# Output stage of a hybrid decoder step: column groups, a square root, and a later start of the sample's bulk loads

## Chip, cores and metric

The kernel runs on one core of one Trainium2 chip. The metric is the device time of one execution in microseconds (us). All data are float32 unless a tile is said to be bf16. Engines are named as in the profile: PE is TensorE (PEld its weight loads), DVE is VectorE, ACT is ScalarE, POOL is GpSimd, SP is SyncE, which here only issues transfers.

## What is computed

One layer of a decoder over 2048 prompt tokens and 8 sample tokens (one new token for each of 8 sequences with a past). After the input projection, the recurrence and the attention, the part that matters here is this, for every token:

```python
def mixer_output(hg_o, zg, att_o, hg_norm_g_l, w_out_l, dtype):
    ...
    cat = jnp.concatenate([hn, att_o.reshape(B, T, ATT_WIDTH)], axis=-1).astype(dtype)
    return cat @ w_out_l                       # 1024 x 1024

xp = xp + mixer_output(...)                    # the residual, prompt; xs likewise for the sample
h = rmsnorm(xp, norm_ffn_g)                    # x * rsqrt(mean(x*x) + eps) * g
lg = h @ w_rg ; le = h @ w_re                  # router: best of 8 groups, best two of its 8 experts
gates = p_grp * softmax(the two best)          # two exponentials per token here
```

Then 64 experts run over the tokens that chose them, and a last RMSNorm makes the outputs. For the sample tokens the stage also computes their attention over the caches and their recurrence step, from 2 MB loads of the state, of keys and of values.

## The kernel before

The program is a row of blocks: input projection and recurrence, prompt attention, **output projection and routing** (`project_out_and_route`, from L1194; called "the output stage" below), experts, and the final combination. Only the output stage is touched.

It works on 17 tiles n of 128 rows: 0 to 15 are the prompt, 16 (`LAST`) holds the 8 sample rows. Each engine has its own program, written out by hand, and they meet at semaphores; within an engine the order of the text is the order of the work. One pass n of the loops does:

- **TensorE** (L1464 on): `project(n, 0)`, the first half (512 columns) of the tile's projection: eight matmuls of `catT` against `w_out` into `o_ps[0]` (L1409); `turn_rows(n-1)`, the transposes of the normalised rows `h2` of the tile before (L1433), for which it waits for ScalarE; ranks and a table of earlier tiles; `turn_att(n+1)`; `project(n, 1)`; `take_logits(n-1)` (L1442), the router's matmuls, for which it waits for DVE's drains. A matmul of float32 data shows as two instructions in the trace.
- **DVE** (L1809 on): `add_input(n, 0)` adds the projection to the residual `xr` (L1719); `drains(n-1)` copies the transposed rows out of PSUM (L1674); table and ranks; `put_att(n+1)` (L1712); `merge(n+2)`, the merging of the three attention patterns, which waits for the loads `parts` of that tile (L1683 on) and for ScalarE's `shares` (L1689); `add_input(n, 1)`; `merge_end(n+2)` (L1706); `mean` (L1828); `routing(n-1)` (L1604 to L1636); `refine_rsqrt`, which improves a guess of the inverse root and gives `rstd` (L99 to L105); `routing_end(n-1)` (L1641 to L1646), which waits for both exponentials of `gates(n-1)`; and `sample_piece(n)`, a share of the sample's own work, among it in passes 1 to 6 a product with the keys and its sum (L1743, L1745) and in passes 3 and 4 the new state (L1734).
- **ScalarE** (L1550 on): `shares(n+2)` (one exponential, L1539); the sum of squares (L1557); the guess of the inverse root by a logarithm and an exponential (L92, L94, each behind an ACT_TABLE_LOAD of its own); `gates(n-1)` (two exponentials, L1543 and L1546); `h2` (L1565), which waits for `rstd(n)`; in passes 1 and 2 also 32 scalings for the sample's state (L1573).
- **SP** loads `parts`, `catT` and the inputs two tiles ahead and stores results; `load_parts(2)` waits for the merged attention of tile 0.
- **POOL** issues the sample's loads: two small ones at once, then, when tile 0's `parts` and `catT` have landed, the state, the values for the state, four more and two small stores (L1376 to L1383), the rest later as buffers come free.

The sample tile goes the same way as a prompt tile: in pass 15 DVE puts its 8 columns per chunk into `catT` (L1793, L1795), and TensorE runs all 16 matmuls of 128x128 weights by 512 columns on it, though only 8 of the 128 columns hold tokens. At its end the stage counts the tokens per expert, and only then can the experts start.

Two places that the prediction's steps touch, on ScalarE and on DVE:

```python
guess_rsqrt(nc, act, guess[:], mean[:], logged, n + 1, guessed)      # L1559, ScalarE
if n:
    gates(n - 1)
act.wait_ge(rstd_ready, n + 1)
...
dve.wait_ge(group_exp_ready, m + 1)                                  # L1639, DVE, routing_end(m)
dve.wait_ge(ratio_ready, m + 1)
```

Of the kernel before, what the change touches and what calls it, by code (L numbers as in the profile page):

```python
# [11 lines left out]
ALU = mybir.AluOpType  # L12
ACT = mybir.ActivationFunctionType
# [3 lines left out]
P = 128  # L17
# [4 lines left out]
NS = 8  # L22
# [1171 lines left out]
def project_out_and_route(nc, A, S, O, R, W):  # L1194

    with ExitStack() as ctx:
# [50 lines left out]
        probsT = sb("s_probsT", [P, 4, NS, GROUP])  # L1247
        picked = sb("s_picked", [P, 2, ATW])
        cat = sb("s_cat", [NS, D])
        s_junk = sb("s_junk", [NS, HGD])  # L1250
        o_sum, o_mean, o_guess, o_tmp, o_rstd = (sb(n, [NS, HGH]) for n in ("so_sum", "so_mean", "so_guess", "so_tmp", "so_rstd"))

# [40 lines left out]
            sem(n + "3") for n in ("pv_done", "picked_ready", "att_filled", "cat_ready", "catT_filled", "catT_ready"))  # L1293
        o_filled, o_squared, o_mean_ready, o_log, o_guessed, o_steps, o_rstd_ready, hn_steps = (
            sem(n + "3") for n in ("so_filled", "so_squared", "so_mean_ready", "so_log", "so_guessed", "so_steps", "so_rstd_ready", "shn_steps"))
        block = ctx.enter_context(nc.Block())
        LAST = TILES

# [71 lines left out]
        @block.gpsimd  # L1370
        def _(pool):
            pool.dma_start(cols[:], S["sample_cols"]).then_inc(cols_in, 16)
            pool.dma_start(gate_row[:], sample(SG)).then_inc(gate_in, 16)
            pool.wait_ge(parts_in[0], 16)
            pool.wait_ge(cat_in[0], 16)
            pool.dma_start(state, A["state_hgrn"][0].rearrange("b h k v -> k b h v")).then_inc(state_in, 16)  # L1376
            pool.dma_start(ring[1], everywhere(SV)).then_inc(wide_in, 16)
            pool.dma_start(own_q[:], sample(SAQ).rearrange("b (h e) -> b h e", e=ATD)).then_inc(picks_in, 16)
            pool.dma_start(own_k[:], sample(SAK).rearrange("b (h e) -> b h e", e=ATD)).then_inc(picks_in, 16)
            pool.dma_start(aq_wide, everywhere(SAQ)).then_inc(aq_in, 16)  # L1380
            pool.dma_start(ring[0], window(A["cache_attn_k"], DILATIONS[0])).then_inc(keys_in[0], 16)
            pool.dma_start(A["new_k_sample"][:, WIN - 1, :], sample(SAK)).then_inc(stored, 16)
            pool.dma_start(A["new_v_sample"][:, WIN - 1, :], sample(SAV)).then_inc(stored, 16)  # L1383

            pool.wait_ge(score_ready, 2)
            pool.dma_start(ring[0], window(A["cache_attn_k"], DILATIONS[1])).then_inc(keys_in[1], 16)
            pool.wait_ge(state_done, 2)
            pool.dma_start(A["new_hgrn_sample"].rearrange("b h k v -> k b h v"), state).then_inc(state_stored, 16)
            pool.dma_start(ring[1], window(A["cache_attn_k"], DILATIONS[2])).then_inc(keys_in[2], 16)
            pool.wait_ge(score_ready, 4)  # L1390
            pool.dma_start(ring[0], window(A["cache_attn_v"], DILATIONS[0])).then_inc(values_in[0], 16)
            pool.wait_ge(score_ready, 6)
            pool.dma_start(av_row, sample(SAV).unsqueeze(0)).then_inc(av_in, 16)
            pool.dma_start(ring[1], window(A["cache_attn_v"], DILATIONS[1])).then_inc(values_in[1], 16)
            pool.wait_ge(pv_done, 1)
            pool.dma_start(ring[0], window(A["cache_attn_v"], DILATIONS[2])).then_inc(values_in[2], 16)
            pool.wait_ge(stored, 32)

        @block.tensor
        def _(pe):  # L1400
# [6 lines left out]
            def terms(n, half, of):  # L1407
# [2 lines left out]
                                            start=(c == 0), stop=(c == KT - 1))  # L1410
                return last

            def project(n, half):
                u = n % 2
                if half == 0:
                    if n < TILES:
                        pe.wait_ge(cat_in[u], 16 * (n // 2) + 16)
                        pe.wait_ge(attT_ready, n + 1)
                    else:
                        pe.wait_ge(catT_ready, 2)  # L1420
                if n:
                    pe.wait_ge(x1_ready, 2 * n - 1 + half)
                terms(n, half, range(KT) if n else range(HGH, KT)).then_inc(o_done, 1)
# [111 lines left out]
        @block.scalar  # L1535
        def _(act):
            def shares(n):
                act.wait_ge(rise_ready, n + 1)
                nc.scalar.activation(share_of[:], rise[:], ACT.Exp).then_inc(share_ready, 1)  # L1539

            def gates(m):
                act.wait_ge(neg_ready, m + 1)
                nc.scalar.activation(group_exp[:], logits[:, 0:GROUPS], ACT.Exp, bias=neg_top[:], accum_out=group_sum[:])\  # L1543
                  .then_inc(group_exp_ready, 1)
                act.wait_ge(behind_ready, m + 1)
                nc.scalar.activation(ratio[:], behind[:], ACT.Exp).then_inc(ratio_ready, 1)  # L1546

            shares(0)
            shares(1)
            for n in range(NT):  # L1550
                u = n % 2
                if n + 2 < TILES:
                    shares(n + 2)
                act.wait_ge(x1_ready, 2 * n + 2)
                if n:
                    act.wait_ge(rstd_ready, n)
                nc.scalar.activation(junk[:], xr[u][:], ACT.Square, accum_out=square_sum[:]).then_inc(squared, 1)  # L1557
                act.wait_ge(mean_ready, n + 1)
                guess_rsqrt(nc, act, guess[:], mean[:], logged, n + 1, guessed)  # L1559
                if n:  # L1560
                    gates(n - 1)
                act.wait_ge(rstd_ready, n + 1)
                if n >= 2:
                    act.wait_ge(h_stored[u], 16 * (n // 2))
                nc.scalar.activation(h2[:, u, :].rearrange("p (t q) -> p t q", t=KT), xr[u][:].rearrange("p (q t) -> p t q", t=KT),  # L1565
                                     ACT.Copy, scale=rstd[:]).then_inc(h2_ready, 1)
                if n in (1, 2):
                    act.wait_ge(cols_in, 16)
                    act.wait_ge((state_in, wide_in)[n - 1], 16)
                    of = (state, ring[1].rearrange("p b (h e) -> p b h e", h=HGH))[n - 1]  # L1570
                    for b in range(NS):
                        for h in range(HGH):
                            last = nc.scalar.activation(of[:, b, h, :], of[:, b, h, :], ACT.Copy, scale=cols[:, 3 - n, h, b:b + 1])  # L1573
                    last.then_inc(state_steps, 1)
                if n == 6:
                    act.wait_ge(o_filled, 1)
                    for h in range(HGH):
                        if h:
                            act.wait_ge(o_squared, h)
                        nc.scalar.activation(s_junk[:], s_ps[1][0:NS, h * HGD:(h + 1) * HGD], ACT.Square, accum_out=o_sum[:, h:h + 1])\  # L1580
                          .then_inc(o_squared, 1)
                if n == 7:
                    act.wait_ge(o_mean_ready, 1)
                    guess_rsqrt(nc, act, o_guess[:], o_mean[:], o_log, 1, o_guessed)
                if n == 8:
                    act.wait_ge(peak_steps, 2)
                    nc.scalar.activation(probs[:, 0:3 * P], s_ps[0][0:NH, 0:3 * P], ACT.Exp, scale=-1.0, bias=peak[:]).then_inc(exp_done, 1)
                    nc.scalar.activation(probs[:, 3 * P:3 * P + 1], new_score[:], ACT.Exp, scale=-1.0, bias=peak[:]).then_inc(exp_done, 1)
            gates(LAST)

        @block.vector
        def _(dve):
# [128 lines left out]
            def sample_piece(n):  # L1721
# [67 lines left out]
                if n == 15:  # L1789
                    dve.wait_ge(catT_filled, 1)  # L1790
                    dve.wait_ge(o_done, 2 * TILES - 2)
                    turned = s_ps[1][:, 0:KT * NS].rearrange("p (c b) -> p c b", c=KT)
                    nc.vector.tensor_tensor(catT[0][:, 0:HGH, 0:NS], turned[:, 0:HGH, :],  # L1793
                                            head_gain[:].unsqueeze(2).broadcast_to([P, HGH, NS]), ALU.mult).then_inc(catT_ready, 1)
                    nc.vector.tensor_copy(catT[0][:, HGH:, 0:NS], turned[:, HGH:, :]).then_inc(catT_ready, 1)  # L1795

            nc.vector.memset(so_far[:, 0, :], 0.0).then_inc(taken_ready, 1)
            nc.vector.tensor_copy(before_bf[:], O["before"][:]).then_inc(taken_ready, 1)
            nc.vector.memset(ones_bf[:], 1.0)
            nc.vector.memset(ones[:], 1.0)  # L1800
            nc.vector.memset(table[:], 0.0)
            nc.vector.memset(q_diag[:], 0.0).then_inc(diag_ready, 1)
            nc.vector.memset(probsT[:], 0.0).then_inc(probsT_ready, 1)
            merge(0)
# [2 lines left out]
            merge(1)  # L1807
            merge_end(1)
            for n in range(NT + 3):  # L1809
                if n < NT:  # L1810
                    add_input(n, 0)
                if 1 <= n <= NT:
# [16 lines left out]
                if 1 <= n <= NT:  # L1829
                    routing(n - 1)  # L1830
                if n < NT:
                    dve.wait_ge(guessed, n + 1)
                    if n:
                        dve.wait_ge(h2_ready, n)
# [600 lines left out]
```

## Time and profile before

| what | value |
|---|---|
| median of 3 runs | 2956.31 us (2950.52 to 2958.31) |
| the profiled execution, device time | 2961.93 us |
| its span, first to last instruction | 2960.1 us |
| busy: TensorE, DVE, ScalarE, POOL | 93%, 67%, 28%, 13% of the span |
| mean granted TensorE clock | 0.960 of full speed |
| output stage, first load to last count | 1346.88 to about 1727.6 us of the span |

Shares are means over the whole span, and the stages have different limits; so the prediction reads the output stage by itself, by windows of the trace that are cut at the end of `rstd` of each tile. In a line of the trace, `out<-in` are the program's names with buffer numbers left out, and brackets give how long the engine sat idle just before and what ended that. The windows' columns are: stretch and its length, then for each engine busy time and number of instructions, then the granted clock (1.00 is full), the mean busy share of the DMA engines and GB/s.

### The profile page before, as it was taken

The numbers are of one execution on the slowest core, as the hardware profiler recorded it, in microseconds if no ns is written. First come the engines' busy times: TensorE is split into PE (matmuls) and PEld (weight loads), VectorE is DVE, ScalarE is ACT, GpSimd is POOL, SyncE is SP. The second block draws the span as 40 slices with busy tenths as digits, with TensorE's granted clock in tenths as the row PEclk, the third lists the DMA queues.
The fourth block names the chain that finished last, engine by engine and source line by source line (L and its number), as shares of the span: only waits on it lengthen the run. The fifth ranks groups of instructions, "written<-read, shape, count | busy, mean of one in ns | idle before, by whom it ended". The sixth has DMA issues, their size and how long they took to land. (4 is left out here: it accounts for less than half of the span.)

```text
span 2960.1 us, 47840 instructions
## 1 busy us (share of the span) xinstructions
PE 2747.5 (93%) x17665; PEld 1470.8 (50%) x17665; DVE 1978.6 (67%) x4067; ACT 834.9 (28%) x1765; POOL 393.6 (13%) x532
## 2 busy tenths in 40 slices
PE   8999999999999899997899959999999999999950
PEld 4555555555555488884455424444444444444420
DVE  5777677766777566665987467566566566656649
ACT  2222222222222255562543212222222222222122
POOL 1121111211112004341000000000000000000025
PEclk9999999999999899898999979999999999999975
DMA  8322332223322266547564449999999999999968
GB/s 307 133 82 82 113 120 93 81 81 117 118 91 81 83 187 201 159 140 234 175 219 172 189 157 409 411 407 417 411 408 412 415 411 411 412 411 409 407 238 350
DMA packets 192263, 722.00 MB, mean 244 GB/s; under 512 B 63008, under 2 KB 99888, under 8 KB 166576
## 3 DMA queue, kind: packets, MB, share of 16 engines
q1 hardware_dynamic: 161152, 610.19, 53.7%
q0 software_dynamic: 23568, 85.34, 8.4%
q10 hardware_dynamic: 7456, 25.37, 2.3%
q8 instruction: 47, 0.77, 0.1%
q14 instruction: 40, 0.33, 0.0%
HBM read 616.48 MB, written 171.47 MB: 266 GB/s over the span
## 5 line engine op out<-in xcount | busy, mean ns | idle before, releaser
L386 PE MATMUL z_ps<-w_in,xT 128*128 128x512 f32 x1792 | 790.0, 594 | 2.3 <-DMA w_in<-in_w_in_dram 2.3
L386 PEld LDWEIGHTS z_ps<-w_in,xT 128*128 128x128 f32 x1792 | 333.5, 191 | 379.0 <-issue 379.0
L2049 PE MATMUL a_ps<-w_gate,xT 128*64 128x512 f32 x1024 | 456.0, 598 | 3.4 <-DVE hidden L2149 2.8
L2049 PE MATMUL a_ps<-w_up,xT 128*64 128x512 f32 x1024 | 456.1, 599 | 0.0
L2133 DVE COPY hiddenT<-h_ps 128x384 f32<-128x384 f32 x64 | 35.7, 558 | 375.5 <-PE h_ps L2067 375.5
L2049 PEld LDWEIGHTS a_ps<-w_gate,xT 128*64 128x64 f32 x1024 | 135.7, 137 | 286.9 <-issue 285.9
L1409 PE MATMUL o_ps<-w_out,catT 128*128 128x512 f32 x544 | 249.8, 614 | 13.5 <-DMA catT<-scratch_catT 6.7
L2077 PE MATMUL ya_ps<-w_down,hiddenT 128*64 128x512 f32 x1024 | 235.4, 602 | 1.3 <-ACT y L2006 1.3
L2058 PE MATMUL b_ps<-w_up,xT 128*32 128x256 f32 x2048 | 233.4, 381 | 0.0
L2058 PE MATMUL b_ps<-w_gate,xT 128*32 128x256 f32 x2048 | 233.4, 380 | 0.0
L2145 DVE RECIPROCAL sig_a<-sig_a 64x512 f32<-64x512 f32 x64 | 214.1, 3345 | 2.2
L1070 ACT ACTIVATE probs<-probs,att_rows 128x256 f32<-128x256 f32 (+1 forms) x384 | 143.6, 449 | 119.7 <-DVE att_rows L1104 119.7
L1104 DVE CUSTOM_DVE_ANT_0 probs<-s_ps,masks 128x256 f32<-128x256 f32 (+1 forms) x384 | 115.9, 362 | 89.6 <-PE s_ps L1009 74.2
L1409 PEld LDWEIGHTS o_ps<-w_out,catT 128*128 128x128 f32 x544 | 104.9, 198 | 136.3 <-issue 123.3
L2003 ACT ACTIVATE y<-ya_ps 64x512 f32<-64x512 f32 x128 | 75.8, 592 | 328.8 <-PE yb_ps L2081 327.2
L1045 PE MATMUL ao_ps<-v,probsT 128*128 128x65 f32 x1200 | 155.6, 285 | 4.0 <-DVE probsT L1113 4.0
L1045 PEld LDWEIGHTS ao_ps<-v,probsT 128*128 128x128 f32 x1200 | 145.1, 198 | 25.6 <-issue 22.1
L2058 PEld LDWEIGHTS b_ps<-w_gate,xT 128*32 128x32 f32 x2048 | 114.1, 110 | 84.0
L1984 POOL TENSOR_TENSOR carrier<-still 1x1 f32<-1x1 f32 x66 | 12.1, 183 | 999.8 <-DVE index L2118 999.2
L2077 PEld LDWEIGHTS ya_ps<-w_down,hiddenT 128*64 128x64 f32 x1024 | 68.2, 137 | 138.1 <-issue 136.7
L2049 PEld LDWEIGHTS a_ps<-w_up,xT 128*64 128x64 f32 x1024 | 135.8, 137 | 0.0
L701 DVE TENSOR_REDUCE attn<-masked 128x128 f32<-128x1024 f32 x64 | 122.8, 1919 | 4.6
(370 smaller groups left out, 4120.4 us busy)
## 6 DMA issues: line engine op xcount, KB each, us to landing
w_gate<-in_w_expert_gate_dram SPq DMA_DIRECT2D x64, 2048.0 KB, 9.0
w_up<-in_w_expert_up_dram SPq DMA_DIRECT2D x64, 2048.0 KB, 15.0
w_down<-in_w_expert_down_dram SPq DMA_DIRECT2D x64, 2048.0 KB, 15.9
scratch_y_slots<-y ACTq DMA_DIRECT2D x64, 384.0 KB, 10.5
scratch_y_slots<-blank POOLq DMA_DIRECT2D x6, 2688.0 KB, 15.0
w_in<-in_w_in_dram SPq DMA_DIRECT2D x7, 2048.0 KB, 17.9
scratch_att<-att_rows SPq DMA_DIRECT2D x48, 264.0 KB, 2.2
parts<-scratch_att SPq DMA_DIRECT2D x16, 792.0 KB, 5.6
```

Of the source, the lines that this page charges most:

```text
L386: last = nc.tensor.matmul(z_ps[(u + g) % 2][:], xT[:, u, t, :], w_in[:, t, Z_COLUMN[g]:Z_COLUMN[g] + 512], start=(t == 0), stop=(t == KT - 1))
L701: nc.vector.reduce_sum(attn[:, h % 2, :], masked[:].rearrange("p l t -> p t l"), axis=AX.X)\
L1045: last = nc.tensor.matmul(out, probsT[:, g % 2, a, at:at + P], v1[:, x % V_SLOTS, h, :], start=(j == 0), stop=(j == len(tiles) - 1))
L1070: last = nc.scalar.activation(probs[:, g % 2, a, at], probs[:, g % 2, a, at], ACT.Exp, scale=-1.0, bias=rows[:, k % ROWS_HELD, h, ROW - 1: ...
L1104: last = nc.vector.tensor_tensor_reduce(probs[:, g % 2, a, at], s_ps[g % 2][a][:, at], masks[:, 2 * P - n:], 1.0, FAR, ALU.add, ALU.min, r ...
L1409: last = nc.tensor.matmul(o_ps[half][:], catT[n % 2][:, c, :], w_out[:, c, half * 512:half * 512 + 512], start=(c == 0), stop=(c == KT - 1))
L2003: nc.scalar.activation(y[0:WIDE, u, k * 512:k * 512 + 512], ya_ps[k * WIDE:(k + 1) * WIDE, :], ACT.Copy)\
L2049: last = nc.tensor.matmul(a_ps[k * WIDE:(k + 1) * WIDE, :], xT[:, u, c, 0:WIDE], w[:, u, c, :], start=(c == 0), stop=(c == KT - 1))
L2058: last = nc.tensor.matmul(b_ps[k * REST:(k + 1) * REST, :], xT[:, u, c, WIDE:CAP], w[:, u, c, k % 2 * Q:k % 2 * Q + Q], start=(c == 0), st ...
L2077: nc.tensor.matmul(ya_ps[k * WIDE:(k + 1) * WIDE, :], hiddenT[:, c, 0:WIDE], w_down[:, u, c, k * 512:k * 512 + 512], start=(c == 0), stop= ...
L2133: nc.vector.tensor_copy(hiddenT[:], h_ps[:]).then_inc(hiddenT_ready, 1)
L2145: nc.vector.reciprocal(sig_a[:], sig_a[:]).then_inc(sig_a_steps, 1)
```

## The change

- **Sample tile.** `project(LAST, ·)` no longer runs 8 matmuls of 128 columns per half. The eight chunks of 128 rows are spread over four column groups of 32 columns of the array: group i takes chunks 2i and 2i+1, so that each group holds a quarter of the sum in 32 rows of `o_ps`. DVE copies both halves to SBUF (`quarters`, which lies in the tile `scaled`), and one more matmul per half with a matrix of four stacked identities (`quarter_sum`) adds the quarters. DVE therefore writes `catT` in four pieces instead of two.
- **Square root.** ScalarE's guess is one square root; DVE takes its reciprocal behind `routing(n-1)`. `gates(n-1)` moves behind `h2`.
- **Bulk loads.** POOL waits until the second load into the first `parts` buffer (tile 2's) has landed, instead of tile 0's `parts` and `catT`.

```diff
+        quarter_sum = sb("quarter_sum", [P, GROUP])
+        quarters = scaled[:].rearrange("p k e -> p (k e)")[:, 0:D].rearrange("p (a e) -> p a e", a=2)
...
-            pool.wait_ge(parts_in[0], 16)
-            pool.wait_ge(cat_in[0], 16)
+            pool.wait_ge(parts_in[0], 32)
             pool.dma_start(state, A["state_hgrn"][0].rearrange("b h k v -> k b h v")).then_inc(state_in, 16)
...
+            def project_samples():
+
+                pe.wait_ge(catT_ready, PAIRS)
+                pe.wait_ge(x1_ready, 2 * LAST)
+                for j in range(2):
+                    for half in range(2):
+                        for i in range(4):
+                            of = slice(GROUP * i, GROUP * (i + 1))
+                            last = nc.tensor.matmul(o_ps[half][of, :], catT[0][:, 2 * i + j, of],
+                                                    w_out[:, 2 * i + j, half * 512:half * 512 + 512], start=(j == 0), stop=(j == 1),
+                                                    tile_position=(0, GROUP * i))
+                        if j:
+                            last.then_inc(quarters_done, 1)
+
+            def add_quarters(half):
+                pe.wait_ge(quarters_ready, half + 1)
+                nc.tensor.matmul(o_ps[half][0:GROUP, :], quarter_sum[:], quarters[:, half, :], start=True, stop=True).then_inc(o_done, 1)
+
             def project(n, half):
                 u = n % 2
+                if n == LAST:
+                    if half == 0:
+                        project_samples()
+                    return add_quarters(half)
...
                 act.wait_ge(mean_ready, n + 1)
-                guess_rsqrt(nc, act, guess[:], mean[:], logged, n + 1, guessed)
-                if n:
-                    gates(n - 1)
+                nc.scalar.activation(guess[:], mean[:], ACT.Sqrt).then_inc(logged, 1)
                 act.wait_ge(rstd_ready, n + 1)
                 if n >= 2:
                     act.wait_ge(h_stored[u], 16 * (n // 2))
                 nc.scalar.activation(h2[:, u, :].rearrange("p (t q) -> p t q", t=KT), xr[u][:].rearrange("p (q t) -> p t q", t=KT),
                                      ACT.Copy, scale=rstd[:]).then_inc(h2_ready, 1)
+                if n:
+                    gates(n - 1)
...
-                    nc.vector.tensor_tensor(catT[0][:, 0:HGH, 0:NS], turned[:, 0:HGH, :],
-                                            head_gain[:].unsqueeze(2).broadcast_to([P, HGH, NS]), ALU.mult).then_inc(catT_ready, 1)
-                    nc.vector.tensor_copy(catT[0][:, HGH:, 0:NS], turned[:, HGH:, :]).then_inc(catT_ready, 1)
+                    for i in range(4):
+                        two, at = slice(2 * i, 2 * i + 2), slice(GROUP * i, GROUP * i + NS)
+                        if i < 2:
+                            nc.vector.tensor_tensor(catT[0][:, two, at], turned[:, two, :],
+                                                    head_gain[:, two].unsqueeze(2).broadcast_to([P, 2, NS]), ALU.mult).then_inc(catT_ready, 1)
+                        else:
+                            nc.vector.tensor_copy(catT[0][:, two, at], turned[:, two, :]).then_inc(catT_ready, 1)
...
+            nc.vector.reduce_sum(quarter_sum[:], ident[:].rearrange("p (i m) -> p m i", i=4), axis=AX.X)
             nc.vector.memset(q_diag[:], 0.0).then_inc(diag_ready, 1)
...
             for n in range(NT + 3):
+                if n == LAST:
+                    for half in range(2):
+                        dve.wait_ge(quarters_done, half + 1)
+                        nc.vector.tensor_copy(quarters[:, half, :], o_ps[half][:]).then_inc(quarters_ready, 1)
                 if n < NT:
                     add_input(n, 0)
...
                     routing(n - 1)
                 if n < NT:
+                    dve.wait_ge(logged, n + 1)
+                    nc.vector.reciprocal(guess[:], guess[:]).then_inc(guessed, 1)
                     dve.wait_ge(guessed, n + 1)
```

## Rows read from the trace of the kernel before

**Rows 1.** Windows of passes 3 to 16: busy PE, PEld, DVE, ACT, POOL.

```profile
1425.65:1446.84 21.19, 18.91 (x64) 10.07 (x64) 18.18 (x57) 16.11 (x43) 0.93 (x1) 0.92 0.74 224
1446.84:1490.13 43.29, 38.29 (x169) 23.85 (x170) 40.74 (x115) 13.77 (x22) 3.47 (x3) 0.88 0.61 215
1490.13:1513.58 23.45, 23.45 (x87) 12.47 (x85) 18.36 (x56) 6.87 (x11) 0.00 (x0) 1.00 0.55 211
1513.58:1533.04 19.46, 18.81 (x71) 9.89 (x69) 18.19 (x57) 8.21 (x19) 1.44 (x2) 1.00 0.74 216
1533.04:1550.88 17.84, 15.93 (x62) 8.85 (x62) 14.58 (x58) 9.83 (x15) 0.00 (x0) 1.00 0.53 181
1550.88:1569.18 18.30, 17.68 (x69) 9.56 (x68) 16.79 (x64) 7.52 (x13) 0.00 (x0) 1.00 0.40 146
1569.18:1587.04 17.86, 17.32 (x88) 8.53 (x88) 14.36 (x58) 6.87 (x11) 0.88 (x1) 1.00 0.44 150
1587.04:1625.60 38.56, 37.95 (x161) 19.43 (x160) 27.64 (x108) 13.74 (x22) 0.00 (x0) 1.00 0.56 192
1625.60:1646.47 20.87, 20.87 (x74) 10.45 (x73) 15.08 (x57) 6.89 (x11) 0.00 (x0) 1.00 0.73 290
1646.47:1682.28 35.81, 31.03 (x125) 17.30 (x123) 18.20 (x89) 13.30 (x20) 0.00 (x0) 0.99 0.48 192
1682.28:1707.52 25.24, 19.36 (x60) 9.93 (x60) 8.75 (x47) 6.64 (x10) 0.00 (x0) 0.84 0.10 42
```

**Rows 2.** Timeline of pass 5, ScalarE and DVE around rstd: start, duration, instruction.

```profile
1488.02 0.28 ACT L1543 ACTIVATE group_exp<-logits,neg_top 128x8 f32<-128x8 f32 x1
...
1488.30 0.19 ACT L1546 ACTIVATE ratio<-behind 128x1 f32<-128x1 f32 x1
...
1489.97 0.16 DVE L105 TENSOR_TENSOR rstd<-guess,tmp 128x1 f32<-128x1 f32 x1
1490.05 0.16 DVE L1641 RECIPROCAL p_group<-group_sum 128x1 f32<-128x1 f32 x1
...
1490.16 2.15 ACT L1565 ACTIVATE h<-xr,rstd 128x1024 f32<-128x1024 f32 x1 [1.68 <-DVE rstd L105]
```

**Rows 3.** Groups by line, ScalarE's table loads: count, busy us, mean ns, idle before.

```profile
L92 ACT ACT_TABLE_LOAD x51 | 65.4, 1283 | 0.9
L94 ACT ACT_TABLE_LOAD x51 | 65.4, 1283 | 0.9
```

**Rows 4.** Start of the stage: timeline, and DMA issues (KB, us to landing).

```profile
1353.27 1.73 POOL L1376 DMA_DIRECT2D w_up<-in_state_hgrn_dram  x1 [4.79 <-DMA parts<-scratch_att]
...
1357.99 0.91 POOL L1381 DMA_DIRECT2D w_gate<-in_cache_attn_k_dram  x1
...
1358.55 7.46 SPq L1314 DMA_DIRECT2D parts<-scratch_att  x2
...
1375.21 0.17 DVE L1683 TENSOR_TENSOR least<-parts 128x8 f32<-128x8 f32 x1 [8.16 <-DMA parts<-scratch_att]
...
1405.59 2.27 DVE L1743 TENSOR_TENSOR w_gate<-w_gate,w_up 128x2048 f32<-128x2048 f32 x1
...
1416.14 0.20 DVE L1689 TENSOR_TENSOR part_den<-share_of,parts 128x24 f32<-128x24 f32 x1 [1.84 <-ACT share_of L1539]
...
w_gate<-in_cache_attn_k_dram POOLq DMA_DIRECT2D x1, 2048.0 KB, 41.0
...
parts<-scratch_att SPq DMA_DIRECT2D x16, 792.0 KB, 5.6
```

**Rows 5.** Timeline: the sample's values (pass 10), the sample tile, its drains.

```profile
1581.66 3.64 PE L1512 MATMUL s_ps<-w_gate,s_probsT 128*32 128x512 f32 x32
...
1683.38 9.66 PE L1409 MATMUL o_ps<-w_out,catT 128*128 128x512 f32 x16 [5.88 <-DVE catT L1795]
...
1693.89 7.11 PE L1409 MATMUL o_ps<-w_out,catT 128*128 128x512 f32 x16
...
1710.97 1.48 DVE L1674 TENSOR_TENSOR h2T<-t_ps,ffn_gain 128x512 f32<-128x512 f32 x2 [2.73 <-PE t_ps L1433]
```

More of the change, by code:

```diff
@@ L1295, in project_out_and_route @@
             sem(n + "3") for n in ("so_filled", "so_squared", "so_mean_ready", "so_log", "so_guessed", "so_steps", "so_rstd_ready", "shn_steps"))
+        quarters_done, quarters_ready = sem("quarters_done"), sem("quarters_ready")
         block = ctx.enter_context(nc.Block())
@@ L1411, in terms @@
                 return last
+            def project_samples():
[13 more added lines that the diff above has]
+                nc.tensor.matmul(o_ps[half][0:GROUP, :], quarter_sum[:], quarters[:, half, :], start=True, stop=True).then_inc(o_done, 1)
             def project(n, half):
                 u = n % 2
+                if n == LAST:
+                    if half == 0:
+                        project_samples()
+                    return add_quarters(half)
                 if half == 0:
[L1416 to L1420, printed above, removed]
+                    pe.wait_ge(cat_in[u], 16 * (n // 2) + 16)
+                    pe.wait_ge(attT_ready, n + 1)
                 if n:
```

## Prediction, made before the changed kernel was run

> **What bounds the kernel now.** I went from the page (TensorE 93% busy over the span, DVE 67%) to the one stage that the diff touches, the output stage, and cut it at the moments when `rstd` of a tile is written (L105), so that a window is one pass n of the loop: it runs from the end of rstd(n-1) to the end of rstd(n). [rows 1] has passes 3 to 16 (4 and 5, 11 and 12, 14 and 15 in one row each). Look there at length against DVE busy. Passes 4 and 5 take 43.29 us for 40.74 us of DVE work: 1.28 us of gaps per pass and no wait, so DVE alone sets their pace, and passes 3 and 7 are nearly the same (18.18 of 21.19, 18.19 of 19.46). These carry the sample's keys and state on DVE. Passes 8 and 10 (17.84 and 17.86) hold some 14.5 us of DVE work; there the pace is set by a ring: the second half of a tile's projection, DVE's input add, merge end, routing and `rstd`, ScalarE's `h2`, TensorE's next transposes. In 6 and 13 TensorE is busy for the whole pass.
>
> Then I read the timeline of one tile [rows 2]. After the last step of `rstd` (starts 1489.97, 0.16 long) DVE goes on at once: L1641, the first step of `routing_end`, starts at 1490.05, because the two exponentials of `gates` (1488.02 and 1488.30) were finished 1.5 us before. The same `rstd` lets ScalarE start `h2` at 1490.16, 2.15 us long. The order of those two things on ScalarE is what the diff turns round.
>
> **The change, part by part.**
>
> *Square root in place of log and exponential, gates behind h2.* Removed on ScalarE, per tile: the second table load (1.28 us) and the second activation (0.20 by the like ones in [rows 2], 0.19 to 0.28). Moved: the two exponentials with their own table load now come after `h2`. The number of loads per tile stays at two; [rows 3] shows that today's pair does cost two. The Trainium skill, ScalarE: Activation LUTs, section Table sets: the hidden batching unit, says that log followed by exponential needs one load, since one set has both, and that exponential and square root lie in different sets. The trace goes against the first half (51 loads at each of the two lines for 51 pairs); for the second half no row here shows the two functions side by side. By the first half the old tiles would have one load less than they show; the stop worked out next hangs on the new load alone, so the sum would be the same.
>
> On DVE, the order is unchanged: `routing_end(n-1)` comes right behind `rstd(n)` and waits for both exponentials. They will end 0.03 (from rstd to h2) + 2.15 (h2) + 1.28 (load) + 0.47 (from the start of the first exponential to the end of the second) = 3.9 us after rstd, 4.0 with a hop, where L1641 today begins 0.08 before rstd's end [rows 2, 3]. So DVE stands still for **4.1 us** in each of 16 tiles. It also gets one reciprocal and one semaphore hop, 0.16 (L1641 is the same operation) and 0.04: **0.2 us**. Behind the waiting DVE stand the sample piece, the next input add, the drains, `put_att` and the next merge; TensorE and SP wait for those.
>
> What that is worth per pass: the new DVE chain is its busy time + 1.28 + 4.3; where it is longer than the pass of today, it is the new pass [rows 1].
> - Pass 3: 23.76 against 21.19, +2.6. Passes 4 and 5: +4.3 each, +8.6.
> - Pass 6: 23.94 against 23.45, +0.5. Pass 7: 23.77 against 19.46, +4.3.
> - Pass 8: 20.16, +2.3. Pass 9: 22.37 against 18.30, +4.1. Pass 10: 19.94, +2.1.
> - Passes 11 and 12: 27.64 + 11.16 = 38.80 against 38.56, +0.2. Pass 13: 20.66 against 20.87, -0.2: TensorE, busy throughout there today, comes in with a lead.
> - Passes 14 and 15 have no merge on DVE (18.20 busy of 35.81), so the wait is covered by idle time; the ring gets only the reciprocal, +0.4 together. If that cover is gone they cost 4.1 each.
>
> Sum **+24.9 us**. If pass 13 and the TensorE part of 11 give nothing back, +26.5; if the waits of TensorE slow it down at its next start, up to 3 more.
>
> *Bulk loads behind tile 2's partial results.* No SP step moves. On GpSimd's queue one wait replaces two, and behind it stand eight loads and stores: state, values for the state, two small ones, the wide query, the first keys, two row stores. Today they start at 1353.27, with tile 0's parts; SP issues the loads of tiles 2 and 3 from 1358.55, and merge(2) then waits 8.16 us, to 1375.21 [rows 4]. With the queues to itself tile 2's load should need about the median of the sixteen, 5.6 us, or a little less, so it lands near 1363.5 and the bulk starts 10 us late. The 8.16 us and, in pass 0, where DVE waits for the guess, the one table load and activation (1.5 less 0.2) are gained: DVE reaches the sample piece of pass 1 some 9.5 + 2 us earlier (TensorE no longer idles before the first transposes), less 4.3: about 1398 instead of 1405.59. But that piece (L1743, 1405.59) reads the keys, the last of the bulk: 41.0 us from issue (1357.99) to landing, so today 1399. Moved by 10 us it is 1409; the first load will not have to share its first 5 us, so I take 1405, with 1399 and 1410 as ends. DVE therefore starts the piece 0.6 us earlier, not 8. Behind it the wait for ScalarE's shares (1.84 us, [rows 4]) is swallowed by DVE's own stop, and the reciprocal costs 0.2: **-2.2 us** at rstd(2), ends -8.2 and +2.8.
>
> *Sample tile in column groups.* The tile's sixteen matmuls are 32 instructions. Now: 16 of them in 9.66 us (behind 5.88 us of idle time) and 16 in 7.11; from the first at 1683.38 to the end of the sixteen at 1701.0 and of the input add behind them it is 18.4 us, with 0.7 for an add that reads 128x512 from PSUM (L1674's two take 1.48) [rows 5]. New: 32 instructions of 128x32 by 128x512 in four groups. The sample's values use exactly that form: 32 in 3.64 us [rows 5], so the groups do run side by side. With the slow start of the 9.66 (2.5 us more than 7.11) I put 6.1 us; the first DVE copy (0.7) lies under the end of it, the second follows (0.7), while TensorE does the first sum (2 instructions at 7.11/16 = 0.44, 1.0 with start and end); then add 0.7, drains 1.3, table and ranks 1.6 as today, and the second add 0.7, whose sum is hidden by them. From the start: 11.6 us. **-6.8 us**, ends -8 (fast start) and -4.
>
> The `catT` that starts it comes behind `routing_end` of pass 15, so it is **4.1 us** late, and four small copies instead of two add 0.2: **+4.3**. TensorE already idles for it, so nothing covers this. The reduction for `quarter_sum` stands before the first merge and lies under the wait for tile 0's parts, which land only shortly before 1353.27; uncovered it would cost at most what L1674's two passes over 128x512, eight times its data, take: 1.5.
>
> *End.* rstd(16): +0.2. `routing_end(15)` (five steps like L1641, 0.8 with hops) now ends 4.8 us behind rstd(16); the drains of the sample tile begin today at 1710.97, 3.45 behind its end at 1707.52 [rows 1, 5]: **+1.35**.
>
> **Sum:** 24.9 - 2.2 - 6.8 + 4.3 + 0.2 + 1.35 = +21.7 us against the profiled execution's 2961.93 us. That execution lies 5.6 us above the median of the three runs (2956.31) and just above their highest; I add the difference to the median: **2978.0 us**. Own range by the ends above, not all at once: 2970 to 2988.
>
> **The rivals.**
> 1. *The stop is hidden (not slower).* If TensorE set the pace of every tile, DVE's 4.1 us would fill idle time and each pass would get 0.2. For it: DVE is idle for 3 to 6 us in passes 8 and 10 to 13 [rows 1]. Against it: not in 4, 5 and 7, and merge, input add and `rstd` stand in series behind the stop. It decides where DVE has over 4.3 us of waits in a pass. Price: passes 3 to 15 +2.6; keys in time by 1398, -9.2; sample tile, catT and end -1.0: -7.6, so 2948.7. 12%.
> 2. *Square root and exponential share a table set,* so no load stands behind h2. Then the stop is 2.8: 1.28 less in eight passes, at catT and at the end, -12.8: 2965. For it: nothing; today's two loads per pair speak for small sets. 8%.
> 3. *The column groups run one after the other,* the change does not do what it says: 32 x 0.44 = 14 instead of 3.64: 2988. Against it the 3.64 us of the same form. 5%.
> 4. *A switch costs more than the load's row.* Were the engine drained at each switch for as long again, ten counted stops would grow by 1.28 us: 2991. In the tile of [rows 2] no such gap is seen: `h2` and the exponentials follow within 0.1 us of what they wait for. The Trainium skill, ScalarE: Activation LUTs, section What ACT_TABLE_LOAD costs, puts 2.66 us on a switch, of which 1.28 is the load, as here, and the rest a drain. 4%.
>
> **How the numbers follow.** The forecast has 71%. A difference of 0.3% (8.9 us) is about what a measurement of this kernel can tell from none: the border lines are 2947.4 and 2965.2. Slower: 65 of the forecast's 71, 2 of rival 2, rivals 3 and 4: 0.76. Same: 5 of the forecast, 5 of rival 1, 6 of rival 2: 0.16. Faster: 7 of rival 1 and 1 from an early landing: 0.08. The range goes from 2952, above rival 1, to 2990, between rivals 3 and 4.
>
> **What would show it.** Right: L1641 idles about 4 us behind ScalarE's L1546 in 16 tiles; passes 4 and 5 last near 26 us each; merge(2) no longer waits for parts, and L1743 of pass 1 waits for the keys; the projection of the sample tile takes under 7 us and TensorE idles near 10 us before it. Wrong: L1641 without a wait, no table load behind h2, passes 8 and 10 still under 18.2 us, or keys landing before 1398.

## The result, and the profile after

The changed kernel takes **2984.05 us** (median of 4 runs, 2980.66 to 2984.81) beside 2954.91 (4 runs, 2950.52 to 2958.31) of the kernel before: a ratio of 1.0097, 95% interval 1.008 to 1.0114. The forecast was 2978.0, the range 2952 to 2990. Its profiled execution is 2984.11 us, 22.2 above that of before. In it the output stage starts 4.2 us earlier (first `catT` load at 1342.69, before at 1346.88) though nothing ahead of it was changed, and what lies behind the sample tile's drains is 1.9 shorter; so from its first load to those drains the stage lost 28.2 us. Below, "from the start" counts from that first load.

The windows of the passes, cut at the ends of rstd as in [rows 1] (length, then busy PE, PEld, DVE, ACT, POOL, the granted clock, DMA share, GB/s):

```profile
1426.30:1450.09 23.79, 17.57 (x65) 9.13 (x64) 18.42 (x56) 16.10 (x42) 0.93 (x1) 1.00 0.70 200
1450.09:1502.08 51.99, 42.94 (x183) 26.04 (x184) 41.24 (x114) 13.52 (x20) 3.47 (x3) 0.87 0.58 202
...
1525.90:1549.68 23.78, 20.14 (x67) 11.27 (x67) 18.42 (x56) 8.09 (x18) 1.44 (x2) 0.86 0.69 199
1549.68:1570.40 20.72, 18.50 (x62) 10.67 (x63) 14.72 (x58) 9.74 (x14) 0.00 (x0) 0.84 0.37 130
1570.40:1593.01 22.61, 19.24 (x72) 9.82 (x70) 16.98 (x65) 7.42 (x12) 0.00 (x0) 1.00 0.34 118
1593.01:1612.66 19.65, 17.44 (x85) 9.79 (x86) 14.32 (x56) 6.75 (x10) 0.88 (x1) 0.91 0.40 136
...
1708.01:1730.11 22.10, 10.97 (x64) 4.55 (x64) 10.42 (x50) 6.53 (x9) 0.00 (x0) 0.73 0.12 48
```

Passes 3, 7, 8, 9 and 10 are 1.8 to 4.3 us longer than in [rows 1], 4 and 5 together 8.7, while DVE's busy time grew by 0.24 in pass 3: DVE waits longer, it does not work more. The last row, pass 16, is 3.1 shorter. Where DVE waits is seen in the timeline of pass 5, beside [rows 2]:

```profile
1501.92 0.16 DVE L105 TENSOR_TENSOR rstd<-guess,tmp 128x1 f32<-128x1 f32 x1
1502.12 2.15 ACT L1584 ACTIVATE h<-xr,rstd 128x1024 f32<-128x1024 f32 x1 [3.77 <-DVE rstd L105]
1504.28 1.28 ACT L1564 ACT_TABLE_LOAD   x1
...
1505.58 0.30 ACT L1564 ACTIVATE group_exp<-logits,neg_top 128x8 f32<-128x8 f32 x1
...
1505.87 0.19 ACT L1567 ACTIVATE ratio<-behind 128x1 f32<-128x1 f32 x1
1506.16 0.16 DVE L1662 RECIPROCAL p_group<-group_sum 128x1 f32<-128x1 f32 x1 [4.08 <-ACT ratio L1567]
```

Read it downward: `h2`, the table load, two exponentials, and only then DVE's first step of `routing_end`, with 4.08 us of idle time ahead of it. Before, that step began 0.08 us before rstd's own end. The waits view counts the same wait over the run (us in total, times, longest):

```profile
DVE p_group L1662 <- ACT ratio L1567: 65.2, 16, 4.1
```

The start of the stage, beside [rows 4]:

```profile
1358.91 1.73 POOL L1378 DMA_DIRECT2D w_up<-in_state_hgrn_dram  x1 [14.62 <-DMA parts<-scratch_att]
...
1362.50 0.16 DVE L1704 TENSOR_TENSOR least<-parts 128x8 f32<-128x8 f32 x1
...
1363.63 0.91 POOL L1383 DMA_DIRECT2D w_gate<-in_cache_attn_k_dram  x1
...
1407.58 2.29 DVE L1764 TENSOR_TENSOR w_gate<-w_gate,w_up 128x2048 f32<-128x2048 f32 x1 [13.98 <-DMA w_gate<-in_cache_attn_k_dram]
```

merge(2) (L1704) no longer waits for its parts: 8.16 us saved. But the bulk starts 16.2 us from the start of the stage (before: 6.4), and DVE gives it all back at the keys' product (L1764): 13.98 us of waiting. The loads in their order in the queue (KB, us from issue to landing):

```profile
w_up<-in_state_hgrn_dram POOLq DMA_DIRECT2D x1, 2048.0 KB, 11.6
w_gate<-scratch_sample POOLq DMA_DIRECT2D x1, 2048.0 KB, 22.8
w_up<-scratch_sample POOLq DMA_DIRECT2D x1, 2048.0 KB, 36.7
w_gate<-in_cache_attn_k_dram POOLq DMA_DIRECT2D x1, 2048.0 KB, 43.8
```

The keys are the last of four loads of 2 MB, and took 43.8 us from issue to landing, where [rows 4] has 41.0.

The sample tile and the drains behind its `rstd`, beside [rows 5]:

```profile
1713.37 5.84 PE L1423 MATMUL o_ps<-w_out,catT 128*32 128x512 f32 x32 [10.35 <-DVE catT L1820]
1718.43 0.69 DVE L1839 COPY scaled<-o_ps 128x512 f32<-128x512 f32 x1 [5.12 <-PE o_ps L1423]
1719.18 1.05 PE L1431 MATMUL o_ps<-scaled,quarter_sum 128*32 128x512 f32 x2
1719.29 0.69 DVE L1839 COPY scaled<-o_ps 128x512 f32<-128x512 f32 x1 [0.17 <-PE o_ps L1423]
...
1721.32 1.04 PE L1431 MATMUL o_ps<-scaled,quarter_sum 128*32 128x512 f32 x2
...
1723.50 0.69 DVE L1740 TENSOR_TENSOR xr<-o_ps,xr 128x512 f32<-128x512 f32 x1
...
1735.02 1.29 DVE L1695 TENSOR_TENSOR h2T<-t_ps,ffn_gain 128x512 f32<-128x512 f32 x2
```

32 instructions side by side in 5.84 us; from the first of them to the end of the second input add 10.8 us, before 18.4. TensorE waits 10.35 us for `catT`, which stands behind a stop of DVE.

### The profile page after: what moved, and what is told of

The parts are those of the page before. It is cut to its first block and busy times, and to the rows that moved or that the text cites. A ratio compares the mean times of both kernels' runs of the same rounds, so it can differ in the third digit from the quotient of the medians.

```text
span 2982.3 us, 47852 instructions
## 1 busy us (share of the span) xinstructions
PE 2739.7 (92%) x17669; PEld 1465.1 (49%) x17669; DVE 1983.1 (66%) x4089; ACT 833.9 (28%) x1748; POOL 376.3 (13%) x532
## 5 line engine op out<-in xcount | busy, mean ns | idle before, releaser
L1411 PE MATMUL o_ps<-w_out,catT 128*128 128x512 f32 x512 | 234.4, 612 | 10.2 <-DMA catT<-scratch_catT 9.3
L1411 PEld LDWEIGHTS o_ps<-w_out,catT 128*128 128x128 f32 x512 | 98.5, 198 | 125.7 <-issue 115.9
```

Source lines behind the costliest of these rows:

```text
L1411: last = nc.tensor.matmul(o_ps[half][:], catT[n % 2][:, c, :], w_out[:, c, half * 512:half * 512 + 512], start=(c == 0), stop=(c == KT - 1))
```

## The experiments

Names in the edits are those of the changed kernel. Whole times of one kernel scatter by 10 to 20 us, so each verdict rests on the median beside runs of the kernel before on the same chip, and on passes inside the trace.

**The yardstick.** The changed kernel, unedited.

> The changed kernel once more, unedited, as the yardstick for the runs beside it on this chip. Every theory expects 2984 us (2980 to 2988). If the whole time of this kernel swings by more than 4 us from chip to chip, edits worth less than that are read from passes within a trace and not from whole times.

2986.61 us (ratio 1.0105, 1.0087 to 1.0124). It stands 2.6 us above the first median. Between rstd(2) and rstd(15) the two traces differ by 0.5 us (282.21 and 281.71).

**Gates back ahead of `h2`.**

```diff
                 nc.scalar.activation(guess[:], mean[:], ACT.Sqrt)...
+                if n:
+                    gates(n - 1)
                 act.wait_ge(rstd_ready, n + 1)
...
                                      ACT.Copy, scale=rstd[:]).then_inc(h2_ready, 1)
-                if n:
-                    gates(n - 1)
```

> Changed kernel, with the two exponentials of gates put back ahead of h2; square root, reciprocal, late bulk loads and column groups stay. Theory (the 4.1 us stop of DVE behind rstd, caused by the place of gates behind h2, is what the change costs): the wait for ratio in routing_end is gone in all 16 tiles, passes 3 to 15 lose 22.3 us (25.1 less 2.6 for the reciprocal), catT comes 4.1 earlier and the end 1.35: -27.8, so 2956 us (2950 to 2962). The late keys stay: rstd(2) is not earlier. Rival (the square root itself costs, by a table load and a reciprocal on the way to rstd, wherever gates stand): at most -6, 2978 or more.

**2953.75 us** (ratio 0.9996, 0.9985 to 1.0007). The theory gave 2956, and the interval leaves out the rival. In the timeline of pass 5 the second table load still stands, but under DVE's routing, and DVE goes straight on:

```profile
1493.87 1.28 ACT L1564 ACT_TABLE_LOAD   x1
...
1495.46 0.18 ACT L1567 ACTIVATE ratio<-behind 128x1 f32<-128x1 f32 x1
1497.61 2.16 ACT L1586 ACTIVATE h<-xr,rstd 128x1024 f32<-128x1024 f32 x1 [1.97 <-DVE rstd L105]
```

Passes 3 to 15 lose 24.7 us (281.71 to 256.98) and pass 16 loses 4.4 (22.10 to 17.73), though this profile is the slowest of twelve executions (2962.30); the DVE-bound passes 4 and 5 are 21.83 each beside 21.65 and 21.64 before, which is the price of the reciprocal, 0.2. So the square root itself is not the loss.

**Gates behind `h2`, without a table load there.** The kernel before with that one move: its guess ends on an exponential, so the table is there.

```diff
                 guess_rsqrt(nc, act, guess[:], mean[:], logged, n + 1, guessed)
-                if n:
-                    gates(n - 1)
...
                                      ACT.Copy, scale=rstd[:]).then_inc(h2_ready, 1)
+                if n:
+                    gates(n - 1)
```

> Kernel before, with gates moved behind h2 and nothing else: logarithm and exponential stay, so the exponential's table is still loaded when gates begin and no load stands behind h2. Theory (the stop is h2 2.15 plus the load 1.28 plus the exponentials): the wait for ratio is 2.8 us in place of 4.1 in 16 tiles, passes 3 to 15 +13.8, catT +2.8, the front +1: 2974 us (2970 to 2979). Rival 1 (the load behind h2 costs nothing, the stop is 4.1 without it): 2982. Rival 2 (a switch of table costs more than its row): the stop falls below 2.2, 2968 or less.

**2974.09 us** (ratio 1.0062, 1.0044 to 1.008), the theory's 2974. The timeline of pass 5 and the waits view:

```profile
1472.62 2.13 ACT L1563 ACTIVATE h<-xr,rstd 128x1024 f32<-128x1024 f32 x1 [2.05 <-DVE rstd L105]
1474.66 0.28 ACT L1543 ACTIVATE group_exp<-logits,neg_top 128x8 f32<-128x8 f32 x1
...
1475.23 0.16 DVE L1641 RECIPROCAL p_group<-group_sum 128x1 f32<-128x1 f32 x1 [2.64 <-ACT ratio L1546]
```

```profile
DVE p_group L1641 <- ACT ratio L1546: 42.4, 16, 2.7
```

Without the load the stop is 2.64, with it 4.08: the load costs 1.44 where it is uncovered, its row says 1.28. Most of the rest is in these rows: without the load the first exponential starts 0.09 us before `h2` ends (1474.66 and 1474.75), with it 0.03 us of gaps stand around the load. The stop refutes rival 2 (under 2.2), the interval rival 1 (2982). Passes 3 to 15 grew by 13.83 us, expected 13.8; luck has a part in that, since in pass 6, which by the prediction's rule was to stay as it was, this trace has 22.18 us and the one of before 23.45.

**DVE asks later.** ScalarE's order stays as changed; `routing_end` of a tile moves into the next pass.

```diff
+                if 2 <= n <= NT:
+                    routing_end(n - 2)
                 if 1 <= n <= NT:
                     routing(n - 1)
+                if n == NT:
+                    routing_end(NT - 1)
...
-                if 1 <= n <= NT:
-                    routing_end(n - 1)
                 sample_piece(n)
```

> Changed kernel, with DVE's routing_end moved from behind rstd(n) to just ahead of the next pass's routing; ScalarE's order (gates behind h2) stays. Theory (only DVE's waiting place matters, not ScalarE's order): the exponentials end long before they are asked for, no wait for ratio is left but at the last tile, the same -27.8 as with gates ahead of h2: 2956 us (2950 to 2962). Rival (ScalarE's order itself holds the ring up, for instance the exponentials delay the next Square): passes 8 to 10 stay above 19.5 us and the time above 2970.

**2969.83 us** (2962.62 to 2983.81; ratio 1.0059, 1.0038 to 1.0079): a miss for the theory, which had 2956; the rival's 2970 is met to 0.2, and its passes 8 to 10 above 19.5 us are there (20.79, 21.12, 20.92). Half the loss is back, half stays. The profiled execution (the fastest of the six, 7.2 us under their median, so it holds less than the whole remainder) shows what remains. In pass 9 DVE does not wait for `ratio`, but for the sample's softmax, which ScalarE has behind the same load and exponentials:

```profile
1558.28 0.15 DVE L1790 TENSOR_SCALAR s_probs<-s_probs 64x1 f32<-64x1 f32 x1 [2.60 <-ACT s_probs L1609]
```

In pass 3 it waits 4.7 us for the merge's shares, with gates ahead 2.0. In both, ScalarE's order holds DVE up through another result, as the rival has it. And `routing_end`'s five steps now lie between `mean` and `rstd`. Pass 10 adds a loss of TensorE's own: it had waited 3.36 us for `h2`, until 1576.98, and then (windows; the last three figures are the granted clock, DMA share, GB/s):

```profile
1576.00:1577.00 1.00, 0.02 (x1) 0.03 (x1) 0.00 (x0) 0.98 (x2) 0.00 (x0) 1.00 0.00 0
1577.00:1580.00 3.00, 3.00 (x17) 2.94 (x18) 1.71 (x4) 1.71 (x4) 0.00 (x0) 0.50 0.74 298
1580.00:1581.00 1.00, 1.00 (x3) 0.44 (x3) 0.96 (x7) 0.00 (x0) 0.00 (x0) 0.80 1.20 221
1581.00:1584.00 3.00, 3.00 (x8) 1.33 (x7) 2.50 (x10) 0.22 (x1) 0.00 (x0) 1.00 0.83 310
```

The clock stood at 0.50, the 1.2 GHz level, for over 3 us after that idle time, and eight transposes took 1.97 us in place of the 1.09 of pass 9.

**The bulk loads back behind tile 0's parts** (the changed kernel):

```diff
-            pool.wait_ge(parts_in[0], 32)
+            pool.wait_ge(parts_in[0], 16)
+            pool.wait_ge(cat_in[0], 16)
```

> Changed kernel, with the bulk loads behind tile 0's parts and catT as before. Theory (the bulk takes as long whenever it starts, so the later start is a loss): merge(2) waits about 8 us for its parts again, DVE is at the keys' product about 8 us later than with the late start, keys land about 9.8 us earlier, so the product begins 5.9 us earlier and rstd(2) too: -5.9, 2978 us (2974 to 2981). Rival (as predicted: the late start is worth its price, the early one gives the 8 us back to merge(2)): within 2 us of the changed kernel or slower, 2983 to 2990.

2982.61 us (2976.99 to 2990.36; ratio 1.0099, 1.0081 to 1.0117). By the whole time this is the rival's 2983 and settles nothing: the interval is as wide as the effect. Inside the trace rstd(2) comes 76.3 us from the start, in the changed kernel 83.6 and 83.2: 7 us earlier, a little over the theory's 5.9. The next run asks the same where the times scatter less.

**The late bulk loads alone,** the same three lines the other way round in the kernel before.

> Kernel before, with GpSimd's bulk loads behind tile 2's partial results and nothing else. Theory (the bulk takes as long as before and starts 10 us later): keys land about 65 us after the stage begins, where DVE begins their product 58.7 us after it today; the 1.8 us wait for ScalarE's shares behind it is absorbed, so rstd(2) is 4.4 to 6.2 us later: 2960 us (2957 to 2963). Rival (the 8 us that merge(2) no longer waits pay for it, as the prediction had it): 2953 us, the kernel before less 2.2.

**2960.23 us** beside 2954.24 (ratio 1.0023, 1.0013 to 1.0032): +6.0, the theory's 2960, and the interval leaves out the rival. DVE's product waits there for the keys:

```profile
1405.70 2.29 DVE L1742 TENSOR_TENSOR w_gate<-w_gate,w_up 128x2048 f32<-128x2048 f32 x1 [16.19 <-DMA w_gate<-in_cache_attn_k_dram]
```

That is 64.6 us from the start, and rstd(2) comes at 83.1; before it was 78.8 (and 75.8 in the kernel with column groups alone, whose start is the same but for one reduction; so this place scatters by 3 from trace to trace).

**The keys first in the late queue.**

```diff
             pool.wait_ge(parts_in[0], 32)
-            pool.dma_start(state, ...)
-            pool.dma_start(ring[1], everywhere(SV))...
             pool.dma_start(own_q[:], ...)
             pool.dma_start(own_k[:], ...)
             pool.dma_start(aq_wide, everywhere(SAQ))...
             pool.dma_start(ring[0], window(A["cache_attn_k"], DILATIONS[0]))...
+            pool.dma_start(state, ...)
+            pool.dma_start(ring[1], everywhere(SV))...
```

> Changed kernel, with the wide query and the first keys moved ahead of state and its values in GpSimd's late queue. Theory (the keys land late because they are last in a queue that moves 8 MB at one rate): keys land some 22 us after the queue starts in place of 45, ahead of DVE, the product of pass 1 waits for nothing, rstd(2) comes 12.6 us earlier (10 to 14): 2971.5 us (2968 to 2976). ScalarE's work on state then starts later, under DVE's work. Rival (the keys' own pattern of rows is what is slow, or ScalarE's wait for state takes the place of the wait for keys): at most 5 us, 2979 or more.

2976.34 us (ratio 1.0074, 1.0053 to 1.0095), 10.3 under the yardstick on the same chip. That lies between theory and rival; the trace decides, where rstd(2) comes at 75.1, 8.1 earlier. The keys land 22.9 us after issue, and their product waits for nothing:

```profile
w_up<-scratch_sample POOLq DMA_DIRECT2D x1, 2048.0 KB, 17.3
w_gate<-in_cache_attn_k_dram POOLq DMA_DIRECT2D x1, 2048.0 KB, 22.9
w_up<-in_state_hgrn_dram POOLq DMA_DIRECT2D x1, 2048.0 KB, 30.1
w_gate<-scratch_sample POOLq DMA_DIRECT2D x1, 2048.0 KB, 42.7
```

So it was the place in the queue that made the keys late. Of the 12.6 us expected 4.5 are missing. A new wait stands there: the merges of passes 1 and 2 wait for their parts, loaded while the bulk runs:

```profile
1378.34 0.17 DVE L1704 TENSOR_TENSOR least<-parts 128x8 f32<-128x8 f32 x1 [4.50 <-DMA parts<-scratch_att]
1405.46 0.17 DVE L1704 TENSOR_TENSOR least<-parts 128x8 f32<-128x8 f32 x1 [3.03 <-DMA parts<-scratch_att]
```

The same order behind the early start was not tried.

**The column groups alone** (in the kernel before: `project_samples`, `add_quarters`, the four copies, `quarter_sum`).

> Kernel before, with the sample tile in column groups alone (project_samples, add_quarters, the four copies into catT, quarter_sum). Theory (the groups run side by side and pass 16 is on the path): from the first matmul of the tile to its second input add 10.8 us in place of 18.4, four copies cost 0.2 more: -7.4, 2947.5 us (2944 to 2951). Rival (the reduction for quarter_sum ahead of the first merge, or another wait in pass 16, takes it back): 2953 or more.

**2949.79 us** (ratio 0.9981, 0.9968 to 0.9994), -6.2, within the theory's range. The interval's upper end is 2954, so the whole time alone does not quite leave out the rival's 2953; the trace does, where pass 16 falls from 25.24 to 17.56 us:

```profile
1673.39:1690.95 17.56, 10.77 (x64) 4.47 (x64) 10.18 (x52) 6.64 (x10) 0.00 (x0) 0.79 0.15 60
```

**Combinations.** Both repairs (gates ahead, keys first); the square root and column groups with gates ahead and the early bulk; and the kernel before with column groups and the late bulk, keys first.

> Changed kernel, with gates ahead of h2 and the keys first in GpSimd's late queue: both repairs. Theory (the two losses are separate): the 2954 us of the kernel with gates ahead, less 13 to 16 us, since there too the product waited for the keys: 2939 us (2936 to 2944), under both kernels. Rival (the losses overlap, or state takes the place of the keys): 2950 or more.

> Changed kernel, with gates ahead of h2 and the bulk loads behind tile 0's parts as before: the square root and the column groups are what is left. Theory (the late start is a loss of its own): the 2954 us with gates ahead alone, less the 5 to 7 us that rstd(2) comes earlier: 2947.5 us (2944 to 2951). Rival (the start of the bulk is worth nothing either way): 2953 or more.

> Kernel before, with column groups and with the late bulk loads, keys first; logarithm, exponential and gates as before. It differs from the kernel with both repairs by the guess alone. Theory (the square root costs the reciprocal, 0.2 us in each of 13 passes, and saves one table load in pass 0 where DVE waits for the guess): 2947.4 less 2.6 plus 1.5: 2946 us (2942 to 2950). Rival (one activation and 0.2 us of ScalarE less per tile make the square root a gain): 2951 or more.

2947.43 us (ratio 0.9973, 0.9961 to 0.9986), 2948.77 (0.998, 0.9967 to 0.9994) and **2942.64** (5 runs; 0.9966, 0.9952 to 0.9979). All three are under both kernels, and the last is the fastest made here; the second and third lie in their theories' ranges. The first misses its 2939: rstd(2) comes 9.2 us earlier than with gates ahead alone (74.9 and 84.1 from the start) where 13 to 16 were expected, and the merges wait for their parts as in the run with the keys first alone. The last is 4.8 below the first, on another chip and with intervals that overlap. In the traces 4.5 of it lies before rstd(2) (70.4 and 74.9), where the first waits 4.3 and 3.3 us for parts and 3.6 for an input, the last 3.7 for parts alone; passes 3 to 15 differ by 1.6 (255.28 and 256.86). The square root as a guess, with gates in their old place, shows no gain; whether it has a part in those waits was not tried.

## Why the prediction was right

**Bound and stop: right.** DVE's stop is 4.08 us where 4.1 was worked out, in 16 tiles, and passes 3 to 15 took +25.08 us (256.63 to 281.71) for +24.9. The two runs with gates (ahead; behind, without the load) show its cause and what it is made of: 2.64 without the load, 4.08 with it. The rule that the longer of today's pass and DVE's chain sets the new pass held to within 0.2 us in 3, 4 to 5, 6 and 7, and missed by 0.6 at most elsewhere up to pass 10. Passes 11 and 12 took 1.1 more than worked out, 14 and 15 1.3 less. Pass 8 is the one that it missed by 0.6: 20.72 us at a granted clock of 0.84, where two other traces with the stop (the yardstick and the one with the early bulk) have 0.91 and 19.99; pass 10 is 19.65 at 0.91 and, in those two, 20.84 and 20.85 at 0.84. These two scatter with TensorE's clock, for which the prediction had left "up to 3 more".

One entry was lucky: pass 6, 23.45 us in [rows 1], is 20.51 to 20.59 in three of the runs without the stop and 22.1 to 22.5 in three others, so a typical run of before loses more there than the +0.5 of the sum. Two traces of the kernel before with one edit that does not touch these passes (late bulk; column groups) have 253.7 us for them in place of 256.63; against those the loss is 28.0, and the match with +24.9 is in part luck. What makes pass 6 scatter stays open.

**Bulk loads: the step that failed.** "-2.2 us at rstd(2), ends -8.2 and +2.8" was +4.8 in the profiled pair and +4.3 with the edit alone (+6.0 in whole time). Beside the 75.8 of the column groups alone it is 7.8, so the size is known to 3 us; the sign is not in doubt. The start 10 us later was as foreseen (16.2 for 6.4), and so was that what DVE gains early, `merge(2)`'s 8.16 us and the time won in pass 0, only becomes a longer wait at L1764: all hung on when the keys land. What failed is the assumption that the bulk would land in less time once it need not share its first 5 us: the keys took 43.8 us, not some 37, and the product could start 64.9 us from the start against 58.7 today, later than even the end of 1410 (63.1 from the start). Where the time went is seen beside the same loads before, issued at the same distances of 1.7, 3.8 and 4.7 us behind the first (the keys' line is in [rows 4]):

```profile
w_up<-in_state_hgrn_dram POOLq DMA_DIRECT2D x1, 2048.0 KB, 11.4
w_gate<-scratch_sample POOLq DMA_DIRECT2D x1, 2048.0 KB, 22.9
w_up<-scratch_sample POOLq DMA_DIRECT2D x1, 2048.0 KB, 34.2
```

The first load, which was to gain, takes 11.6 us for 11.4: with 1.78 MB of SP's queue beside it before and 0.66 MB now, the sharing had cost it nothing. The third, the wide query, lands 16.0 us behind the second, before 13.3; it is 12.8 to 14.0 in the five traces with the early start and 15.6 to 16.2 in the five with the late one in the old order. In that stretch SP's queue moved 1.33 MB in the changed kernel and 0.50 MB before, which is the likely cause, but was not tried by itself. So the bulk became 2.8 us longer (45.7 to 48.5) and not 4 shorter.

**Sample tile and `catT`: right, a little small.** -6.8 + 4.3 + 0.2 = -2.3 for pass 16, measured -3.14. The groups alone are worth 7.7 us in their pass, the late `catT` costs 4.5 (22.10 against 17.56).

**End: right.** Drains 4.91 us behind rstd(16), before 3.45: +1.46 for +1.35.

**The sum.** 4.84 + 25.08 - 3.14 + 1.46 = 28.2 against 21.7: of the 6.5 us between them the failed term makes 7.0, the sample tile takes 0.8 back, and the passes and the end add 0.3. The 22.2 us between the profiled executions come close to the sum by luck: the stage began 4.2 us earlier in one of them. The medians differ by 29.1. Of the rivals, a hidden stop, a shared table set and serial groups are refuted by the rows above. For the dear switch: the load added 1.44 us to the stop, and in the changed kernel it starts 0.01 us behind `h2` and the exponential 0.02 us behind the load. The Trainium skill, ScalarE: Activation LUTs, section What ACT_TABLE_LOAD costs, puts 2.66 us on a switch, of which 1.28 is the load and the rest a drain; these traces agree with the load and show no drain.

## What to carry to other kernels

When work is moved behind another instruction of the same engine, look at who asks for its result and when: here 0.5 us of exponentials behind a 2.15 us copy stopped the pace-setting engine for 2.6 us per tile, and for 4.1 with the table load that went along; asking later brought only half of it back, since other results stood in the same queue. A wait that is removed early in a stage is worth nothing until the next late arrival has been priced, and here that arrival was set by the last place in a queue of 8 MB: issuing first what is needed first gave back what the delay of the queue had cost (rstd(2) at 75.1 us, with the early start 76.3).

## What the runs showed of the hardware that was not expected

Loads of the same 2 MB take very different times. Windows of the changed kernel between the landings (the values, broadcast to 128 partitions from 16 KB; the query, likewise; the keys, rows of their own); the last two figures are DMA share and GB/s:

```profile
1370.50:1383.40 12.90, 11.79 (x48) 6.54 (x46) 7.89 (x14) 5.11 (x6) 0.00 (x0) 1.00 0.95 193
1383.40:1399.40 16.00, 14.10 (x44) 7.11 (x45) 5.33 (x36) 12.18 (x33) 0.00 (x0) 1.00 0.93 238
1399.40:1407.40 8.00, 1.30 (x4) 0.23 (x2) 0.00 (x0) 2.13 (x8) 0.00 (x0) 0.78 1.03 405
```

The DMA engines are busy for 93% or more in all three, but move 193 and 238 GB/s (all transfers of the window counted) with a broadcast under way and 405 with the keys. It is so in every order that was run: from the landing of the load before it, a broadcast took 12.2 to 16.2 us in the thirteen traces, a load with rows of its own 6.5 to 8.5. The traffic beside them does not explain that: with the keys first in the queue, the keys landed 6.5 us behind the query while SP's queue moved 0.38 MB; in the changed kernel the values took 12.9 us beside 0.41 MB. Whether the single source or the form of the rows is what slows the broadcast was not tried. Of the 48.5 us from the first issue (1358.91) to the last landing (1407.4) the two broadcasts take 28.9.

And a few microseconds of idle TensorE can cost more than themselves: after 3.36 us the clock stood at its 1.2 GHz level for over 3 us. The length of the idle time alone does not decide it: behind 3.46 us in pass 4 of the kernel with column groups and keys first the clock stayed at 1.00 and the transposes took 1.09 us, behind 2.75 us in pass 5 of the kernel before they took 1.97. The mean clock goes with the time of a run: 2962.62 us at 0.963, 2983.81 at 0.955 for the same kernel (`routing_end` late).
